# A hybrid state-space and attention block on eight cores: inverse norms in eight columns, state scans joined into four, an angle table built as a product, and first weights in halves

## The chip, the cores and the metric

The kernel runs on the 8 NeuronCores of one Trainium2 chip, the same program on every core. The metric is device microseconds of the slowest core, lower is better; the time of a kernel is the median of its runs. Each core has five engines with instruction streams of their own: TensorE (PE, with its weight loads listed as PEld), VectorE (DVE), ScalarE (ACT), GpSimd (POOL) and SyncE (SP), which here issues the DMA transfers. They wait for each other through semaphores that the kernel sets by hand.

## The reference

One transformer-like block on x of 1024 tokens by 1024 features, in float32:

```python
h = rms_norm(x, g_pre_mix);  proj = h @ w_in
u_ssm, qkv_dsa, qkv_fox, f_logit = split(proj)
y_ssm = s5_mixer(u_ssm, ...)        # 16 groups x 64 complex states: h[t] = abar * h[t-1] + bbar u[t]
                                    # y = Re(C h) + d*u ; gelu ; gated by sigmoid(g @ w_glu + b_glu)
y_dsa = dilated_attention(...)      # 6 heads, union of windows (128,1) (512,4) (2048,16)
y_fox = forgetting_attention(...)   # 6 heads, causal, bias = cumulated log sigmoid(f_logit)
x = x + rms_norm(concat(rms_norm of the three) @ w_out)
x = x + rms_norm((silu(gate) * up) @ w_down)          # d_ff = 2816
```

`rms_norm` divides a token's row by the root of its mean square.

## The kernel before, in words

Each core computes 128 of the 1024 output rows and recomputes for itself what it needs of the keys, values and states of earlier tokens. Float32 products are made of three TensorE products of a rounded part and a rest (`three`, L1325 to L1327): for each operand ScalarE copies the rounded part (`..._hi`) and VectorE or GpSimd subtracts it to get the rest (`..._lo`). The order of all work on each engine is the order in which the code is written; nothing is scheduled by a tool.

The first 130 us, which the change touches, go so:

- **Input.** SyncE loads x transposed in 8 parts (`xt`), the weights of the state mixer (`u_raw`), then the first query weights (`qw_raw`, 1536 KB) and the first value weights (`slot_raw`, 1560 KB). ScalarE splits and squares, VectorE makes the rests and adds the squares up into `rb`, TensorE multiplies (`ps<-op,uh`).
- **Inverse norms.** Two TensorE products with a matrix of ones (L1342) sum the squares over partitions, so that the sum of every token stands in every partition, 128x1024. VectorE scales it (`rv`, L814), ScalarE takes logarithm and exponential (L477, L480), and VectorE refines the root by four operations of 128x1024 (`rt`, `rb`). `rb` scales what has tokens along the free dimension. `rn` has the same numbers with tokens along partitions: VectorE takes them out of `rb` with the identity, 8 times (L832).
- **Queries and values.** `queries` (24 products of 384 columns), then `dilated_values(i)` for six tiles of tokens (24 products of 390 columns each). After a tile, `value_high` (ACT) and `value_low` (DVE) move it out of PSUM. The tiles are put between the steps of the state mixer as filling.
- **State mixer.** `ud` is the input scaled by `rb`. VectorE builds `mt` from the powers of abar; TensorE transposes `ud`, `ug`, `two`, `mt`; 64 small products (L1433) give 96 sums over 8 tokens per state for the earlier tokens, 64 more (L1447) the inputs of the core's own 128 tokens. `turned_back` multiplies by an angle table (`e8` for the 96, `e1` for the 128) so that the recurrence has a real decay; `scans` then runs one `tensor_tensor_scan` for each of 8 state groups and each of the real and imaginary parts, 16 of 96 columns and 16 of 128, the second lot starting from `start`. The result is turned forward again (`hs`) and multiplied by the output matrix `cc` (L1556, `y5`). GpSimd builds the tables `e8`, then `cc`, then `e1`, by doubling.
- **Keys and scores.** `keys(n, b)` are 24 products for half b of head pair n; VectorE scales them (`key_evac`, `kf<-ps,rb`), ScalarE and GpSimd split them. `scores(0)`, `row_max(0)` and the loop over 6 pairs follow, then the output projection and the feed-forward part with its 74 weight panels.

## Time and profile before

| | |
|---|---|
| median of 3 runs | 396.12 us (395.6 to 396.84) |
| the profiled execution | 395.13 us |
| its span on the slowest core (core 7) | 393.3 us |
| spans of the eight cores | 390.4 to 393.3 us |
| busy share of the span | PE 90%, DVE 73%, ACT 49%, POOL 51% |
| chain that ended last, by engine | PE 62%, DVE 23%, DMA 5%, issue 3%, SPq 3%, ACT 2% |

The span runs from the first to the last instruction of the core; the execution's time is 1.8 us longer and 1.0 us below the median of the runs. Shares of busy time are averages over stages with different limits, so they don't say what a stage waits for.

### The profile page before, as it was taken

The numbers are of one execution on the slowest core, as the hardware profiler recorded it, in microseconds if no ns is written. First come the engines' busy times: TensorE is split into PE (matmuls) and PEld (weight loads), VectorE is DVE, ScalarE is ACT, GpSimd is POOL, SyncE is SP. The second block draws the span as 40 slices with busy tenths as digits, with TensorE's granted clock in tenths as the row PEclk, the third lists the DMA queues.
The fourth block names the chain that finished last, engine by engine and source line by source line (L and its number), as shares of the span: only waits on it lengthen the run. The fifth ranks groups of instructions, "written<-read, shape, count | busy, mean of one in ns | idle before, by whom it ended". The sixth has DMA issues, their size and how long they took to land.

```text
span 393.3 us, 5106 instructions; the slowest of 8 cores (390.4 to 393.3 us)
## 1 busy us (share of the span) xinstructions
PE 355.8 (90%) x1868; PEld 307.6 (78%) x1868; DVE 285.4 (73%) x378; ACT 192.3 (49%) x300; POOL 198.8 (51%) x212
## 2 busy tenths in 40 slices
PE   5798998999669999999999999786599999999993
PEld 4585997997559979878999888665388888888882
DVE  5696999499999668574211156869868888888863
ACT  6685645110105653735111237764478566666632
POOL 5899999992233611443000103487345566666660
PEclk9988898999978799999999999898698888888897
DMA  7995200002611400753000574476549999999921
GB/s 189 247 286 169 102 2 0 2 2 63 207 55 54 160 2 24 202 205 105 3 2 0 170 268 152 167 252 222 157 162 252 333 328 310 327 321 333 317 48 54
DMA packets 18414, 61.51 MB, mean 156 GB/s; under 512 B 2120, under 2 KB 4168, under 8 KB 18132
## 3 DMA queue, kind: packets, MB, share of 16 engines
q1 hardware_dynamic: 18388, 61.18, 49.5%
q8 instruction: 15, 0.25, 0.3%
q14 instruction: 11, 0.09, 0.1%
HBM read 60.62 MB, written 0.55 MB: 156 GB/s over the span
## 4 chain that ended last, share of the span: by engine, by line
PE 62%; DVE 23%; DMA 5%; issue 3%; SPq 3%; ACT 2%; DVEq 0%; ACTq 0%
PE ps L1325 18%; PE ps L1326 17%; PE ps L1327 17%; DMA qw_raw<-w_q 5%; DVE zz L887 4%; DVE tm L749 3%; PE ps L1517 2%; PE ps L1504 2%; SPq L378 2%; DVE mb L749 1%; DVE hn L749 1%; DVE zz L749 1%; DVE slot_lo L749 1%; DVE tm L832 1%; DVE hn L1126 1%
## 5 line engine op out<-in xcount | busy, mean ns | idle before, releaser
L1176 POOL TENSOR_TENSOR split_a<-panel_raw,split_a 128x1024 fp32r<-128x1024 f32 x12 | 33.1, 2764 | 45.1 <-ACT split_a L601 45.1
L1176 POOL TENSOR_TENSOR k_lo<-kf,k_hi 128x512 fp32r<-128x512 f32 (+2 forms) x11 | 14.2, 1295 | 81.8 <-ACT k_hi L511 81.8
L1325 PE MATMUL ps<-op_hi,kw_hi 128*128 128x512 f32 (+2 forms) x96 | 38.0, 395 | 5.4 <-DVE kf L749 3.6
L1325 PE MATMUL ps<-slot_hi,op_hi 128*128 128x384 f32 (+1 forms) x120 | 41.3, 344 | 0.0
L1326 PE MATMUL ps<-slot_lo,op_hi 128*128 128x384 f32 (+1 forms) x120 | 40.7, 339 | 0.0
L1327 PE MATMUL ps<-slot_hi,op_lo 128*128 128x384 f32 (+1 forms) x120 | 40.6, 339 | 0.0
L749 DVE TENSOR_TENSOR split_a<-panel_raw,split_a 128x1024 fp32r<-128x1024 f32 x20 | 36.4, 1826 | 4.8 <-ACT split_a L601 4.6
L1326 PE MATMUL ps<-op_lo,kw_hi 128*128 128x512 f32 (+2 forms) x96 | 36.4, 379 | 0.0
L1327 PE MATMUL ps<-op_hi,kw_lo 128*128 128x512 f32 (+2 forms) x96 | 36.4, 379 | 0.0
L601 ACT ACTIVATE split_a<-panel_raw 128x1024 fp32r<-128x1024 f32 x32 | 32.6, 1051 | 0.0
L838 DVE SCALAR_TENSOR_TENSOR vs<-ps,rn,vs 128x384 fp32r<-128x384 f32 x14 | 8.6, 616 | 29.1 <-ACT vs L487 29.0
L511 ACT ACTIVATE k_hi<-kf 128x512 fp32r<-128x512 f32 (+2 forms) x12 | 6.7, 561 | 44.2 <-DVE kf L749 44.2
L1325 PEld LDWEIGHTS ps<-op_hi,kw_hi 128*128 128x128 f32 x96 | 20.0, 208 | 8.7 <-issue 5.9
L1176 POOL TENSOR_TENSOR split_c<-panel_raw,split_c 128x1024 fp32r<-128x1024 f32 x7 | 21.1, 3018 | 9.5 <-ACT split_c L601 9.5
L1325 PEld LDWEIGHTS ps<-slot_hi,op_hi 128*128 128x128 f32 x120 | 22.6, 188 | 0.1
L1326 PEld LDWEIGHTS ps<-slot_lo,op_hi 128*128 128x128 f32 x120 | 22.7, 189 | 0.0
L1327 PEld LDWEIGHTS ps<-slot_hi,op_lo 128*128 128x128 f32 x120 | 22.6, 188 | 0.0
L1327 PEld LDWEIGHTS ps<-op_hi,kw_lo 128*128 128x128 f32 x96 | 19.9, 207 | 2.6
L1326 PEld LDWEIGHTS ps<-op_lo,kw_hi 128*128 128x128 f32 x96 | 20.1, 209 | 2.1
L487 ACT ACTIVATE vs<-ps,rn 128x384 fp32r<-128x384 f32 x14 | 8.2, 584 | 26.7 <-PE ps L1327 26.7
L553 ACT ACTIVATE pr<-ps,nm 128x704 f32<-128x704 f32 (+1 forms) x12 | 11.8, 983 | 18.6 <-DVE nm L964 18.6
L749 DVE TENSOR_TENSOR split_c<-panel_raw,split_c 128x1024 fp32r<-128x1024 f32 x9 | 19.5, 2180 | 1.4 <-ACT split_c L601 1.4
(312 smaller groups left out, 1068.5 us busy)
## 6 DMA issues: line engine op xcount, KB each, us to landing
panel_raw<-w_panels SPq DMA_DIRECT2D x56, 512.0 KB, 6.1
raw_h<-w_panels SPq DMA_DIRECT2D x9, 512.0 KB, 6.1
raw_e<-w_panels SPq DMA_DIRECT2D x9, 512.0 KB, 6.3
xt<-x_t SPq DMA_DIRECT2D x8, 512.0 KB, 11.7
kw_raw<-w_k SPq DMA_DIRECT2D x6, 512.0 KB, 3.8
fb<-cum_scratch SPq DMA_DIRECT2D x6, 512.0 KB, 5.2
slot_raw<-w_vd SPq DMA_DIRECT2D x1, 1560.0 KB, 23.6
qw_raw<-w_q SPq DMA_DIRECT2D x1, 1536.0 KB, 20.7
```

The lines of the kernel that those rows point to most:

```text
L378: sync.dma_start(xt[:, k, :], x_t[:, k, :]).then_inc(x_in[k], 16)
L487: act.activation(vs[:, m, :, 0:DH], ps[:, bank, 0:ATT_W].rearrange("p (h d) -> p h d", d=DH), ACT.Copy, scale=rn[:, m:m + 1]).then_inc(v_h ...
L553: act.activation(pr[:, cols], two_banks(SCORE_BANK[u])[:, at], ACT.Exp, scale=-1.0, bias=nm[:, u:u + 1], accum_out=den[:, u:u + 1]).then_i ...
L601: act.activation(panel(i)[0], raw(i), ACT.Copy).then_inc(panel_high, 1)
L749: return dve.tensor_tensor(out, a, b, op)
L838: dve.scalar_tensor_tensor(out=vs[:, m, :, DH:2 * DH], in0=ps[:, bank, 0:ATT_W].rearrange("p (h d) -> p h d", d=DH), scalar=rn[:, m:m + 1] ...
L887: ins = dve.tensor_tensor_scan(out=zz[:, r, j, 0:n], data0=sp[:, decay, j:j + 1].to_broadcast((P, n)), data1=zz[:, r, j, 0:n], initial=0.0 ...
L1176: return pool.tensor_tensor(out, a, b, op)
L1325: pe.matmul(out, w_hi, x_hi, start=first, stop=False)
L1326: pe.matmul(out, w_hi, x_lo, start=False, stop=False)
L1327: return pe.matmul(out, w_lo, x_hi, start=False, stop=last)
L1504: last = pe.transpose(ps[:, 4 + b, tok(m % 4)], pr[:, tok(m)], ident[:])
```

## The change

Four edits, with reordering around them:

1. The sum of squares comes out of TensorE as 8 columns (tokens along partitions), so `rv`, logarithm, exponential and refinement work on 128x8 (`rs`), and the result is `rn`. `rb` is got back by a product of ones with `diag` (the identity times `rn`, 128x1024), copied from PSUM by ScalarE. The 8 extractions of L832 are gone.
2. Query weights and first value weights are loaded, rounded and split in halves (`KH`), with the spreading product between the two halves of `queries`.
3. `scans` becomes `scan`: one instruction over all 8 groups of a part, with a full table of decays (`decay8`, `decay2`, made by ScalarE) whose first column of each group is 0; `start` is added into the first column of `zz` instead.
4. `e1` is built by GpSimd up to 4 columns, and the other 124 as the product of those 4 with columns of `e8` (three rounds of six operations). `cc` is filled by ScalarE.

Tile 1 of the values no longer comes before the transposes of `ud`; tiles 1 and 2 are cut in halves as filling, and tiles 4 and 5 come after the products L1447. SyncE waits for `e1` too before it loads `lnc`.

```diff
             for k in range(KT):
                 if k == KT - 1:
                     pe.wait_ge(sq_added, KT - 1)
-                    for h in range(2):
-                        last = pe.matmul(ps[:, 4 + h, :], ones_f[:], rb[:, half(h)], start=True, stop=True)
+                    for m in range(NT):
+                        last = pe.matmul(ps[:, 4, m:m + 1], rb[:, tok(m)], ones_f[:, 0:1], start=True, stop=True)
...
             pe.wait_ge(w_split, 1)
-            queries(qw_hi, qw_lo)
+            queries(qw_hi, qw_lo, range(KT // 2))
+            pe.wait_ge(diag_done, 1)
+            for h in range(2):
+                last = pe.matmul(ps[:, 4 + h, :], ones_f[:], diag[:, 4 * h:4 * h + 4, :].rearrange("p m n -> p (m n)"),
+                                 start=True, stop=True)
+            last.then_inc(rb_mm, 1)
+            pe.wait_ge(w_split, 2)
+            queries(qw_hi, qw_lo, range(KT // 2, KT))
             dilated_values(0)
-            dilated_values(1)
...
-            dilated_values(2, range(KT // 2))
+            dilated_values(1, range(KT // 2))
...
-            dilated_values(3)
+            dilated_values(2, range(KT // 2))
...
-            dilated_values(4)
-            dilated_values(5)
+            dilated_values(2, range(KT // 2, KT))
+            dilated_values(3)
...
+            dilated_values(4)
+            dilated_values(5)
+
             def keys(n, b, ks=range(KT)):
...
+            query_weight_low(0)
             dve.wait_ge(sq_mm, 1)
-            dve.tensor_scalar(rv[:], two_banks(4), 1.0 / D, EPS, ALU.mult, ALU.add).then_inc(rb_step, 1)
-            dve.wait_ge(w_high, 2)
-            tt(slot_lo[:], slot_raw[:], slot_hi[:].bitcast(f32), ALU.subtract).then_inc(w_split, 1)
+            dve.tensor_scalar(rs[:, 0, :], ps[:, 4, 0:NT], 1.0 / D, EPS, ALU.mult, ALU.add).then_inc(rb_step, 1)
+            query_weight_low(1)
             dve.wait_ge(rb_step, 2)
...
+            tt(rn[:], rs[:, 1, :], rs[:, 2, :], ALU.mult).then_inc(rn_done, 1)
+            dve.wait_ge(rn_done, 1)
+            dve.wait_ge(ident_set, 1)
+            tt(diag[:], ident[:].unsqueeze(1).to_broadcast((P, NT, P)), rn[:].unsqueeze(2).to_broadcast((P, NT, P)),
+               ALU.mult).then_inc(diag_done, 1)
...
+            act.wait_ge(rb_mm, 1)
+            act.activation(rb[:], two_banks(4), ACT.Copy).then_inc(rb_done, 1)
...
+            def decay_table(table, decay):
+
+                rate = q(decay).unsqueeze(2)
+                act.activation(table[:, :, 0:1], rate, ACT.Copy, scale=0.0)
+                act.activation(table[:, :, 1:], rate.to_broadcast((P, NJ, table.shape[2] - 1)), ACT.Copy)
...
+            value_high(0, 2, VD_BANK[2])
+            value_high(0, 3, VD_BANK[3])
+            act.wait_ge(s5_dve, S5_DVE["start_done"] + 1)
+            decay_table(decay2, DEC2)
             value_high(0, 4, VD_BANK[4])
...
+            def scan(z, r, decay):
+
+                row = z[:, r].rearrange("p j c -> p (j c)")
+                return dve.tensor_tensor_scan(out=row, data0=decay[:].rearrange("p j c -> p (j c)"), data1=row,
+                                              initial=0.0, op0=ALU.mult, op1=ALU.add)
...
+            pool.wait_ge(q_mm, 1)
+            e1_re, e1_im = (by_turn(e1[:, r]) for r in range(2))
+            at_once = ATT_W // (NJ * near)
+            for at in range(1, P // near, at_once):
...
+                tt(e1_re[:, :, there], near_re, far_re, ALU.mult)
+                tt(s1, near_im, far_im, ALU.mult)
+                tt(e1_im[:, :, there], near_re, far_im, ALU.mult)
+                link(tt(s2, near_im, far_re, ALU.mult))
+                tt(e1_re[:, :, there], e1_re[:, :, there], s1, ALU.subtract)
+                link(tt(e1_im[:, :, there], e1_im[:, :, there], s2, ALU.add))
```

VectorE between the query weights and the scaled inputs `ud`, before (`qw`, `slot` are the weights, `rv`, `rt`, `rb` the norms):

```order
L749 TENSOR_TENSOR qw_lo<-qw_raw,qw_hi 128x3072 [waits w_high]
L814 TENSOR_SCALAR rv<-ps 128x1024 [waits sq_mm]
L749 TENSOR_TENSOR slot_lo<-slot_raw,slot_hi 128x3120 [waits w_high]
L749 TENSOR_TENSOR rt<-rb 128x1024 [waits rb_step]
L749 TENSOR_TENSOR rt<-rt,rv 128x1024 [waits dve_chain]
L820 TENSOR_SCALAR rt<-rt 128x1024 [waits dve_chain]
L749 TENSOR_TENSOR rb<-rb,rt 128x1024 [waits dve_chain]
L749 TENSOR_TENSOR ud<-ps,rb 128x2x320 [waits sq_done,u_mm,rb_done]
```

The same place on VectorE of the changed kernel (`rs` holds the steps of the root, `diag` goes to TensorE):

```order
L780 TENSOR_TENSOR qw_lo<-qw_raw,qw_hi 128x1536 [waits w_high]
L848 TENSOR_SCALAR rs<-ps 128x8 [waits sq_mm]
L780 TENSOR_TENSOR qw_lo<-qw_raw,qw_hi 128x1536 [waits w_high]
L780 TENSOR_TENSOR rs<-rs 128x8 [waits rb_step]
L780 TENSOR_TENSOR rs<-rs 128x8 [waits dve_chain]
L853 TENSOR_SCALAR rs<-rs 128x8 [waits dve_chain]
L780 TENSOR_TENSOR rn<-rs 128x8 [waits dve_chain]
L780 TENSOR_TENSOR diag<-ident,rn 128x1024 [waits ident_set,rn_done]
L780 TENSOR_TENSOR slot_lo<-slot_raw,slot_hi 128x1560 [waits w_high] x2
L780 TENSOR_TENSOR ud<-ps,rb 128x2x320 [waits sq_done,u_mm,rb_done]
```

The norms shrank to 8 columns and moved ahead of the value weights; `ud` now waits for ScalarE's copy of `rb`.

VectorE from the own tokens' turning to the forward turning, before (`kf` are the scaled keys, the rows of L887 the scans):

```order
L749 TENSOR_TENSOR zz<-tm 128x1024 [waits dve_chain]
L749 TENSOR_TENSOR kf<-ps,rb 128x448 [waits k_mm,dve_chain]
L887 SCALAR_TENSOR_TENSOR zz<-sp,start,zz 128x128 x8
L749 TENSOR_TENSOR kf<-ps,rb 128x256 [waits k_low,k_mm,dve_chain]
L887 SCALAR_TENSOR_TENSOR zz<-sp,start,zz 128x128 x8
L749 TENSOR_TENSOR tm<-zz,e 128x1024 [waits dve_chain]
L749 TENSOR_TENSOR tm<-zz,e 128x1024
L749 TENSOR_TENSOR hs<-tm 128x1024 [waits dve_chain]
L749 TENSOR_TENSOR kf<-ps,rb 128x448 [waits k_low,k_mm,dve_chain]
```

There in the changed kernel (`vs` is the rest of value tile 5, L922 the joined scans):

```order
L780 TENSOR_TENSOR zz<-tm 128x1024 [waits dve_chain]
L780 TENSOR_TENSOR zz<-zz,start 128x16 [waits dve_chain]
L874 SCALAR_TENSOR_TENSOR vs<-ps,rn,vs 128x6x64 [waits v_high,dve_chain]
L922 SCALAR_TENSOR_TENSOR zz<-decay,zz 128x1024
L780 TENSOR_TENSOR kf<-ps,rb 128x448 [waits k_mm]
L922 SCALAR_TENSOR_TENSOR zz<-decay,zz 128x1024
L780 TENSOR_TENSOR tm<-zz,e 128x1024 [waits dve_chain]
L780 TENSOR_TENSOR tm<-zz,e 128x1024
L780 TENSOR_TENSOR hs<-tm 128x1024 [waits dve_chain]
L780 TENSOR_TENSOR kf<-ps,rb 128x256 [waits k_low,k_mm,dve_chain]
```

Sixteen scans became two, the rest of value tile 5 moved from before the table `start` to behind the own tokens' turning, and each key half comes one place later.

## Rows read from the trace of the kernel before

**Rows 1.** Chain that ended last, 33 to 64 us: start us, us, engine tile line
```profile
33.42 2.78 ACT qw_hi L471
36.23 3.39 DVE qw_lo L749
...
48.67 2.48 DVE ud L749 x4
...
54.86 2.48 DVE mb L749 x2
...
63.45 0.48 DVE q_lo L845
```

**Rows 2.** The same chain, 73 to 116 us
```profile
73.25 2.82 PE ps L1433 x64
76.09 1.83 DVE tm L749 x2
...
93.74 2.37 DVE tm L749 x2
...
115.43 0.64 DVE kf L749
```

**Rows 3.** Timeline of TensorE: start us, us, instruction, [idle time before it, what ended it]
```profile
32.56 2.39 PE L1342 MATMUL ps<-rb,ones_f 128*128 128x512 f32 x4
...
39.67 0.45 PE L1325 MATMUL ps<-qw_hi,op_hi 128*128 128x384 f32 x1 [1.74 <-DVE qw_lo L749]
...
64.06 0.63 PE L1407 MATMUL ps<-ident,two 128*128 128x128 f32 x4 [1.91 <-DVE q_lo L845]
...
91.75 0.28 PE L1325 MATMUL ps<-op_hi,slot_hi 128*6 128x256 f32 x1 [0.48 <-DVE vs L838]
...
99.95 0.44 PE L1325 MATMUL ps<-op_hi,kw_hi 128*128 128x448 f32 x1 [1.74 <-DVEq L881]
107.45 0.38 PE L1325 MATMUL ps<-k_hi,q_hi 64*128 64x256 f32 x1 [1.57 <-POOL k_lo L1176]
116.20 0.71 PE L1325 MATMUL ps<-op_hi,kw_hi 128*128 128x448 f32 x1 [3.58 <-DVE kf L749]
```

**Rows 4.** Stretches: busy us (count) of PE, PEld, DVE, ACT, POOL, granted clock, DMA, GB/s
```profile
22.00:36.00 14.00, 13.95 (x49) 10.29 (x49) 10.51 (x10) 8.91 (x8) 12.98 (x26) 0.81 0.88 255
40.00:44.00 4.00, 4.00 (x16) 4.00 (x15) 4.00 (x2) 3.96 (x4) 3.92 (x5) 0.60 0.50 202
75.97:84.83 8.86, 8.86 (x57) 8.61 (x59) 8.49 (x12) 0.74 (x2) 8.47 (x18) 1.00 0.00 0
86.11:91.27 5.16, 5.16 (x28) 4.43 (x24) 5.12 (x11) 0.00 (x0) 4.92 (x11) 1.00 0.01 3
107.99:112.62 4.63, 4.63 (x25) 4.34 (x24) 4.60 (x6) 0.00 (x0) 1.96 (x1) 0.63 0.01 4
122.60:126.25 3.65, 3.65 (x34) 3.61 (x32) 3.28 (x5) 3.65 (x6) 2.06 (x1) 0.99 0.24 91
150.00:245.00 95.00, 94.34 (x525) 83.49 (x525) 42.07 (x78) 34.92 (x68) 17.63 (x10) 1.00 0.37 117
```

**Rows 5.** Timeline of VectorE, the scans
```profile
82.56 8.47 DVE L887 TENSOR_TENSOR_SCAN zz<-sp,zz 128x96 f32<-128x96 f32 x16
...
101.69 3.96 DVE L887 TENSOR_TENSOR_SCAN zz<-sp,start,zz 128x128 f32<-128x128 f32 x8
...
106.03 5.72 DVE L887 TENSOR_TENSOR_SCAN zz<-sp,start,zz 128x128 f32<-128x128 f32 x8
```

**Rows 6.** All instructions of line 1018: ns min/median/max, first and last start us
```profile
L1018 DVE TENSOR_TENSOR_SCAN fz<-vld,fz x1: 2278/2278/2278, 153.3 to 153.3; 6x1024 f32<-6x1024 f32 x1
```

**Rows 7.** Timeline of GpSimd, the angle tables
```profile
54.97 1.27 POOL L1176 TENSOR_TENSOR ya<-e,wp 128x64 f32<-128x64 f32 x1
...
58.82 0.60 POOL L1176 TENSOR_TENSOR e<-e,ya 128x64 f32<-128x64 f32 x2
...
76.43 0.51 POOL L1176 TENSOR_TENSOR e<-e,wp 128x192 f32<-128x192 f32 x1
```

More of the change, by code:

```diff
@@ L89 @@
 S5_DVE = before(ud_done=2, mt_done=1, xp_used=1, start_done=1, xo_used=1, h_done=1, y5_sum=1, glu_sum=1, y5_gated=1, y5_scaled=1)
-S5_POOL = before(bb_set=1, e8_done=1, cc_set=1, e1_done=1)
+S5_POOL = before(bb_set=1, e8_done=1, e1_done=1)
 NORMS = before(ssm=1, dsa=1, fox=1, z=2, x2=2, o=2)
@@ L181, in block_kernel @@
                     [("qw_hi", [P, KT, ATT_W], f32r), ("qw_raw", [P, KT, ATT_W], f32)],
+                    [("decay8", [P, NJ, NC], f32)], [("decay2", [P, NJ, P], f32), ("turn_tmp", [P, ATT_W], f32)],
                     [("skip", 12 * KB, None), ("qw_lo", [P, KT, ATT_W], f32r)],
@@ L222, in block_kernel @@
         hid_hi_t, hid_lo_t, hid = (rC[n] for n in ("hid_hi_t", "hid_lo_t", "hid"))
-        sq, e1, e8, two, mt, rv, rt, hs, fz, lnc, vld, fb, mix_row, xo, xu, hn, post_row, ffn_row, xo_g, zo = (
-            rD[n] for n in ("sq", "e1", "e8", "two", "mt", "rv", "rt", "hs", "fz", "lnc", "vld",
+        decay8, decay2, turn_tmp, zz8 = (rC[n] for n in ("decay8", "decay2", "turn_tmp", "zz8"))
+        sq, e1, e8, two, mt, diag, hs, fz, lnc, vld, fb, mix_row, xo, xu, hn, post_row, ffn_row, xo_g, zo = (
+            rD[n] for n in ("sq", "e1", "e8", "two", "mt", "diag", "hs", "fz", "lnc", "vld",
                             "fb", "mix_row", "xo", "xu", "hn", "post_row", "ffn_row", "xo_g", "zo"))
@@ L259, in block_kernel @@
         ud_c = ud[:].rearrange("p k (c t) -> p k t c", t=TS)
-        VD_BANK = [4 + i % 3 for i in range(DIL_TILES)]
+        VD_BANK = [(6, 4, 5)[i % 3] for i in range(DIL_TILES)]
         SCORE_BANK = [2] * (UNITS - 1) + [0]
         VF_BANK = [(0, 1, 7)[m % 3] for m in range(NT)]
+        KH = (slice(0, KT // 2), slice(KT // 2, KT))
         def input_parts(k):
@@ L516, in _ @@
             query_copy(0)
+            decay_table(decay8, RHO)
             value_high(0, 0, VD_BANK[0])
@@ L828, in _ @@
                 tt(ud[:, n, FAR:], two_banks(2 * n)[:, FAR:], rb[:, FAR:], ALU.mult).then_inc(s5_dve, 1)
-            dve.wait_ge(ident_set, 1)
-            for m in range(NT):
-                ins = dve.tensor_tensor_reduce(out=tm[:, 0, m, :], in0=rb[:, tok(m)], in1=ident[:], scale=1.0, scalar=0.0,
-                                               op0=ALU.mult, op1=ALU.add, accum_out=rn[:, m:m + 1])
-            ins.then_inc(rn_done, 1)
             def value_low(n, i, bank):
@@ L936, in key_evac @@
                 tt(kf[:, 0:cols.stop - cols.start], key_psum(n, b), rb[:, cols], ALU.mult).then_inc(k_evac, 1)
+            scan(zz, 0, decay2)
             key_evac(0, 0)
-            scans(DEC2, P, start, range(1))
-            key_evac(0, 1)
-            scans(DEC2, P, start, range(1, 2))
+            link(scan(zz, 1, decay2))
             tt(tm[:, 0], zz[:, 0], e1[:, 0], ALU.mult)
@@ L1275, in table, with by_turn @@
                     have, b = have + whole, b + 1
-                pool.sem_inc(s5_pool, 1)
             table(e8, 3, ST)
-            output_blocks()
-            table(e1, 1, P)
+            pool.sem_inc(s5_pool, 1)
+            near = TS // 2
+            table(e1, 1, near)
+            def by_turn(a):
+                return a.rearrange("p j (a b) -> p j a b", b=near)
+            pool.wait_ge(q_mm, 1)
+            e1_re, e1_im = (by_turn(e1[:, r]) for r in range(2))
+            at_once = ATT_W // (NJ * near)
+            for at in range(1, P // near, at_once):
+                new = min(at_once, P // near - at)
+                shape = (P, NJ, new, near)
+                near_re, near_im = (e1[:, r, :, 0:near].unsqueeze(2).to_broadcast(shape) for r in range(2))
+                far_re, far_im = (e8[:, r, :, at:at + new].unsqueeze(3).to_broadcast(shape) for r in range(2))
+                s1, s2 = (by_turn(a[:, 0:NJ * new * near].rearrange("p (j c) -> p j c", j=NJ)) for a in (ya, turn_tmp))
+                there = slice(at, at + new)
+                tt(e1_re[:, :, there], near_re, far_re, ALU.mult)
[4 more added lines that the diff above has]
+                link(tt(e1_im[:, :, there], e1_im[:, :, there], s2, ALU.add))
+            pool.sem_inc(s5_pool, 1)
             def key_low(n, b):
@@ L1351, in _, with queries @@
             last.then_inc(u_mm, 1)
-            def queries(w_hi, w_lo):
-                for k in range(KT):
+            def queries(w_hi, w_lo, ks=range(KT)):
+                for k in ks:
                     last = three(ps[:, 7, 0:ATT_W], op_hi[:, k, OWN], op_lo[:, k, OWN], w_hi[:, k, 0:ATT_W],
                                  w_lo[:, k, 0:ATT_W], k == 0, k == KT - 1)
-                last.then_inc(q_mm, 1)
+                if ks[-1] == KT - 1:
+                    last.then_inc(q_mm, 1)
             def queries_transposed(n):
@@ L1400, in _ @@
                 last.then_inc(s5_pe, 1)
-            dilated_values(2, range(KT // 2, KT))
+            dilated_values(1, range(KT // 2, KT))
             pe.wait_ge(s5_dve, S5_DVE["mt_done"] + 1)
```

119 lines of the change are left out of this document (63 added, 56 removed).

## The prediction, made before the changed kernel ran

> **What bounds the kernel now.** I read the chain that ended last first, then TensorE's timeline for what it waited for, then the stretches by engine. TensorE is busy for 90% of the span, and from 150 to 245 us it works for 94.3 of 95 us [rows 4]. Earlier it does stand still: between 37.9 us (end of the mixer's input products) and 126.25 us (end of the output products) it stands still six times, for 1.74, 1.91, 0.48, 1.74, 1.57 and 3.58 us [rows 3], 11.0 us together. The reader should look at what ended these waits: VectorE each time but one, and GpSimd's wait was for a key that VectorE had scaled late. The chain agrees: from 36 to 64 us and from 76 to 116 us it is a line of VectorE work [rows 1, 2]. So in this stretch VectorE's chain sets the time, and what it loses can be won back only until TensorE has no more gaps. A second price hangs on the waits: after the one that ends at 39.67 the granted clock is 0.60 over 40 to 44 us, and after the one that ends at 107.45 it is 0.63 [rows 4], a mix of the 2.4 and 1.2 GHz levels, while it is 1.00 over 75.97 to 84.83, where TensorE never rested. Lost: 4.0 x 0.40 = 1.6 us and 4.63 x 0.37 = 1.7 us. The keys at 116.20 start slowly in the same way (0.71 us for the first product against 0.44 at 99.95 [rows 3]); I put 1.5 us there. Together 4.8 us.
>
> **Norms in 8 columns and the halves.** The two big products of the squares took 2.39 us [rows 3]. Eight products with one column replace them, bounded by 0 and by 2.39 us; the nearest row is the 16 products of the same 128x128 stationary size with 32 columns, 3.65 us [rows 4], so 0.23 each: 1.8 us. The input products then end near 37.4. On VectorE the query weights land at 33.4 as before, the second half is rounded in 1.4 and subtracted in 1.7 us (halves of 2.78 and 3.39 [rows 1]): 36.5. Four steps on 8 columns, about 0.2 each as an estimate, and `diag`, one 128x1024 operation at 1.24 (the pair took 2.48 [rows 1]), end at 38.7; the value weights' rests, 3.4, at 42.1. TensorE has the first half of the queries ready at 37.4 and needs 2.2 us for it (24 products of a tile take 4.43 [rows 4]), so it finds `diag` ready at 39.6. The spreading product is 2.4 us (the row of the squares again, same shape), new on TensorE. Second half 44.2, tile 0 48.6. ScalarE copies `rb` by 43.1 (2.78 us for 3072 columns, so about 1 us), VectorE scales `ud` in 2.48 and goes through `mt` to `q_lo`, 63.93 - 54.86 = 9.1 us [rows 1], ending at 54.7. TensorE, with transposes and one tile in halves, comes to the transposes of `two` at about 56.6, where VectorE has been ready for 2 us. Before that was 64.06 [rows 3]. Of these 7.5 us, 4.4 are a value tile put off, not saved.
>
> **To the 64 products of L1433.** From 64.06 to 76.07 [rows 2, 3] stood 12.0 us with a whole tile in them; now half a tile, and no wait ahead of it: about 9.4, so they end at 66.0.
>
> **The joined scans.** The 32 scans took 8.47 + 3.96 + 5.72 = 18.15 us [rows 5]. No row has a joined one, but one of 1024 columns with a full table as first operand took 2.28 us [rows 6], on 6 partitions, which I take as the price on 128. Two of 768 and two of 1024 are then 3.5 + 4.6 = 8.1 us. Bounds: the best of the split ones, 3.96/1024 = 3.9 ns a column, would give 13.9 us, the worst, 5.6 ns, 20; below 2.2 ns there is no row. From 66.0 VectorE needs 6.5 us for turning and a value rest (76.09 to 82.56 [rows 2, 5]), 3.5 for scans, 2.7 for `start` and a value rest (91.03 to 93.74), 0.2 for its new product: 78.9. Here the change adds a wait: ScalarE's copy of tile 4 now stands behind `decay2`, which waits for `start`. Table 1.2, copy 0.9, rest 0.6: 81.6 us, with VectorE idle for 2.7 of it.
>
> **The second table.** `e8` ended at 59.4 [rows 7] and I leave it there: `cc` goes to ScalarE, and VectorE's load ahead of it changes little. Four columns of `e1` in twelve short operations are 3 us. The rounds are 12 operations of 384 columns and 6 of 224. 192 columns took 0.51 [rows 7], so 384 is between 0.8 and 1.02 (twice the row), 224 about 0.6: 13.2 to 15.8. Beside VectorE's operations with two SBUF operands GpSimd stalls: 64 columns took 1.27 us in the stretch where VectorE built `mt` [rows 7]. The two scans of 1.75 fall into this stretch, another 3.5. Sum: 79 to 82. I take 82, just behind VectorE.
>
> The Trainium skill (GPSIMD Engine Reference, Specifications) says that GpSimd's SBUF interfaces are shared with VectorE, with contention when a VectorE instruction has two SBUF inputs. This rule speaks against longer scans, and the 1.27 us agree with it; without it the table would end at 78.5 and cost nothing.
>
> **What is late next.** Own tokens' turning is 7.4 us (93.74 to 101.69, less a key's 0.6 [rows 2, 5]); with 0.2 for `start` and 0.6 for the rest of value tile 5 VectorE is at 90.2. TensorE from 66.0: one and a half tiles 6.6, L1447 1.4, two tiles 8.9, first keys 5.2 [rows 4], so 88.1. It then needs the rest of tile 5 and waits 2.1 us: the old 0.48 grows, and I put 1.5 us of slow clock behind it. Behind that wait VectorE runs scan, key, scan, 3.6, key, 4.6, key: 104.6. TensorE wants the third of these keys at 106.8: 6.5 us for the forget gate and a key half (91.75 to 98.21), 5.9 for keys and half the scores (99.95 to 105.88 [rows 3]), about 4.2 for the other half and the short keys at full clock; so the 3.58 us wait goes, with 2.2 us to spare; the waits of 1.74 and 1.57 go too. SyncE waits for `e1` ahead of `lnc` and, behind it, the second query weights; before, both stood behind `start`, which ended just ahead of 93.74 [rows 2], so nothing gets later. The smaller ScalarE work (`cc`, `decay8`, table load) lies beside TensorE's products and costs nothing unless it delays `rb` past 43; each us there would move `q_lo` by one, with 2 us to spare.
>
> **Sum.** Gone: 11.0 of waits and 4.8 of slow clock. Added: 2.39 + 1.8 - 2.39 = 1.8 of products, 2.1 of waiting, 1.5 of slow clock. Gain 10.4 us. By the walk TensorE ends the output products at 90.2 + 6.5 + 5.9 + 4.2 + 5.2 (keys) + 3.65 + 1.5 = 117.1 instead of 126.25 [rows 4]: 9.1 us. I take the middle, 9.8. Everything later, 268.9 us of the profiled 395.13 us, follows from TensorE and its own waits, so it moves along. 395.13 - 9.8 = 385.3; the median of the runs lies 1.0 above the profiled execution, so 386.3 us.
>
> **Rivals.** (A) *GpSimd becomes the bound.* If the four-dimensional patterns cost half as much again, or more of VectorE's operations stall it, `e1` ends at 88 and TensorE waits 5 us more: 391 us (388.5 to 394). For it: the 1.27 us. Against: a 192-column operation ran at 0.51 at 76.43, while VectorE turned the earlier tokens from 76.09 on [rows 2, 7]. (B) *VectorE is early.* The last wait and its slow clock vanish: another 3.6 us, 382.5. Against: ScalarE's `decay2` stands in that line. (C) *The joined scans don't pay.* At 5.6 ns a column they cost 20 us; VectorE's line is 5 us later at tile 5 and 12 at the third key: 395 us, the change undone. (D) *Slower: the clock.* Over 22 to 36 us the granted clock was 0.81 with TensorE busy throughout [rows 4]. If a denser stretch from 38 to 117 fell to that, 79 us x (1/0.81 - 1) = 18 us would be lost: 404 us; it decides from 43 us at 0.81. Against: 150 to 245 us, as busy, ran at 1.00 [rows 4].
>
> On (D) the Trainium skill (TensorE: Matmul & The Clock Gate, Part 1, Seeing it yourself) describes a limiter that takes a die to 13/16 of the clock while three or more of its cores load TensorE. By it 404 would be the forecast; 150 to 245 us disagrees here, 22 to 36 us agrees.
>
> **How the numbers follow.** Forecast as above, 383.5 to 389: 0.62. A 0.17, B 0.10, C 0.05, D 0.05, the rest 0.01 near no change. The range takes the forecast's case, most of A and half of B: 382.0 to 392.0. This kernel's measurement tells about 0.3% (1.2 us) from no change. Faster: 0.62 + 0.17 + 0.10 and half of C, 0.91; same 0.04; slower 0.05.
>
> **What would show it.** The transposes of `two` near 57 us with no wait for `q_lo`; no wait ahead of the queries; L1433's products ending near 66; four scans of 1.7 to 2.3 us; one wait of some 2 us for the rest of value tile 5 near 88; output products ending near 117. The prediction is wrong if scans of 1024 cost far over 2.3 us, if `e1` comes after 85, if the clock in 45 to 117 is below 0.9 on average, or if the loop after 126 us turns out to wait for something that didn't move, most likely a weight transfer.

## The result: faster, by less than half of the forecast

The changed kernel takes 391.60 us (median of 4 runs, 391.16 to 391.92), the kernel before 395.92 us on the same chip (4 runs, 395.6 to 396.84): ratio 0.9881, 95% interval 0.9869 to 0.9894. The forecast was 386.3 us. The time lies inside the range given and the direction is right, but the gain is 4.3 us where 9.8 were forecast, and 5.3 us over the forecast's time have to be found. In all comparisons runs in which one die had a lower clock are left out; where too few remain there is no ratio, and in the traces of such executions only the undisturbed cores are read.

The profiled execution took 391.35 us. Its slowest core is core 7 again, with a span of 389.6 us. First VectorE's line on that core, from the turning of the earlier tokens on; it answers to [rows 2, 5] (columns: start us, us, engine, line, operation, out<-in and shape; in brackets the idle time before it and what ended it):

```profile
68.08 1.82 DVE L780 TENSOR_TENSOR tm<-ps,e 128x768 f32<-128x768 f32 x2 [3.51 <-PE ps L1489]
69.94 1.42 DVE L780 TENSOR_TENSOR zz<-tm 128x768 f32<-128x768 f32 x1
...
75.05 4.18 DVE L922 TENSOR_TENSOR_SCAN zz<-decay,zz 128x768 f32<-128x768 f32 x2
79.27 0.62 DVE L874 SCALAR_TENSOR_TENSOR vs<-ps,rn,vs 128x384 fp32r<-128x384 f32 x1
79.80 0.37 DVE L780 TENSOR_TENSOR tm<-zz,e 128x8 f32<-128x8 f32 x2
80.20 0.53 DVE L780 TENSOR_TENSOR scr<-tm 128x8 f32<-128x8 f32 x1
...
82.45 0.63 DVE L780 TENSOR_TENSOR start<-sp 128x8 f32<-128x8 f32 x1
...
84.03 0.17 DVE L780 TENSOR_TENSOR start<-start,sp 128x16 f32<-128x16 f32 x1
86.10 0.62 DVE L874 SCALAR_TENSOR_TENSOR vs<-ps,rn,vs 128x384 fp32r<-128x384 f32 x1 [1.90 <-ACT vs L509]
86.63 2.34 DVE L780 TENSOR_TENSOR tm<-ps,e 128x1024 f32<-128x1024 f32 x2
...
94.25 0.62 DVE L874 SCALAR_TENSOR_TENSOR vs<-ps,rn,vs 128x384 fp32r<-128x384 f32 x1
94.79 2.28 DVE L922 TENSOR_TENSOR_SCAN zz<-decay,zz 128x1024 f32<-128x1024 f32 x1
```

The joined scans pay: 2.28 us for 1024 columns, as forecast. But the two of 768 take 4.18 us together instead of 3.5, and the small operations that make `start` run from 79.80 to 84.20, 4.4 us. In the kernel before these began at 91.61 and took 1.9 us (without the one new product, 0.2):

```profile
91.61 0.25 DVE L749 TENSOR_TENSOR tm<-zz,e 128x8 f32<-128x8 f32 x2
...
92.88 0.17 DVE L749 TENSOR_TENSOR start<-sp 128x8 f32<-128x8 f32 x1
...
93.36 0.17 DVE L749 TENSOR_TENSOR start<-sp 128x8 f32<-128x8 f32 x1
```

GpSimd's second table had ended there at 91.29, just ahead of them; its last row:

```profile
90.37 0.92 POOL L1176 TENSOR_TENSOR e<-e,ya 128x128 f32<-128x128 f32 x2
```

In the changed kernel the table runs beside the small operations, as the timeline of GpSimd on the same core shows (same columns; [rows 7] before):

```profile
75.26 2.36 POOL L1212 TENSOR_TENSOR e<-e,ya 128x384 f32<-128x384 f32 x1
77.58 2.48 POOL L1212 TENSOR_TENSOR e<-e,turn_tmp 128x384 f32<-128x384 f32 x1
80.13 0.57 POOL L1212 TENSOR_TENSOR e<-e 128x224 f32<-128x224 f32 x1
...
83.02 0.66 POOL L1212 TENSOR_TENSOR e<-e,turn_tmp 128x224 f32<-128x224 f32 x1
```

The two operations beside the joined scans took 2.36 and 2.48 us; the same two operations of the first round, at 68.54 and 69.52, took 1.02 each. Both engines pay. The table ends at 83.68, not far from the forecast's 82.

TensorE's timeline of the same core, to be read against [rows 3]:

```profile
33.66 2.54 PE L1390 MATMUL ps<-ones_f,rb 128*128 128x1 f32 x16
...
59.82 0.60 PE L1463 MATMUL ps<-ident,two 128*128 128x128 f32 x4
...
65.11 2.86 PE L1489 MATMUL ps<-ut,mb 128*64 128x96 f32 x64
...
94.93 0.38 PE L1373 MATMUL ps<-op_hi,slot_hi 128*6 128x256 f32 x1 [5.28 <-DVE vs L874]
...
121.11 0.61 PE L1615 MATMUL ps<-cc,hs 128*128 128x32 f32 x2
```

Six waits have become one, but it is 5.28 us instead of 2.1; on the other cores 6.1 to 7.2. The output products end at 121.72 on core 7 (126.25 before); the median over the cores went from 125.9 (124.0 to 127.4) to 120.0 (119.1 to 121.7). Last the stretches, as in [rows 4] (busy us and count by engine, then the granted clock, the DMA share and GB/s):

```profile
36.00:42.00 6.00, 6.00 (x16) 4.84 (x17) 5.63 (x9) 4.11 (x8) 5.79 (x9) 0.50 0.03 12
42.00:60.00 18.00, 18.00 (x112) 16.75 (x111) 14.55 (x15) 9.38 (x21) 17.30 (x28) 0.99 0.17 60
94.00:101.00 7.00, 6.07 (x32) 3.85 (x33) 6.90 (x6) 0.58 (x1) 2.44 (x1) 0.55 0.00 0
121.72:127.00 5.28, 5.28 (x23) 4.92 (x23) 2.88 (x6) 2.07 (x5) 1.09 (x1) 0.50 0.65 202
150.00:245.00 95.00, 91.92 (x514) 81.41 (x513) 42.71 (x80) 36.02 (x67) 18.12 (x9) 0.99 0.35 118
```

At 0.50 TensorE has the lower of its two levels, 1.2 GHz. It has it right behind the eight products of one column (the trace lists each as two, hence x16), on core 7 for 6 us, and it comes close behind the wait that ended at 94.93 (0.55). Behind the output products it has it too, but so it did in the kernel before, where the 5.28 us from 126.25 on also ran at 0.50. The first is not everywhere: over 34 to 42 us cores 0, 3, 6 and 7 had 0.55 to 0.92, cores 1, 2, 4 and 5 had 1.00.

### The profile page after: what moved, and what is told of

It reads as the page before. It is cut to its first block, busy times and chain, and to the rows that moved or that the text cites. A ratio compares the mean times of both kernels' runs of the same rounds, so it can differ in the third digit from the quotient of the medians.

```text
span 389.6 us, 5077 instructions; the slowest of 8 cores (384.4 to 389.6 us)
## 1 busy us (share of the span) xinstructions
PE 357.8 (92%) x1884; PEld 309.5 (79%) x1884; DVE 272.2 (70%) x339; ACT 194.3 (50%) x311; POOL 194.0 (50%) x178
## 2 busy tenths in 40 slices
DMA packets 18701, 61.50 MB, mean 158 GB/s; under 512 B 2152, under 2 KB 4200, under 8 KB 18676
## 4 chain that ended last, share of the span: by engine, by line
PE 72%; DVE 15%; issue 5%; DMA 3%; ACT 3%; SPq 1%; DVEq 0%; ACTq 0%
PE ps L1373 21%; PE ps L1374 20%; PE ps L1375 20%; DMA u_raw<-w_u 3%; PE ps L1576 2%; DVE tm L780 2%; PE ps L1563 2%; DVE rb L780 2%; DVE zz L780 1%; DVE hn L780 1%; DVE hn L1162 1%; DVE zz L922 1%; PE ps L1489 1%; PE ps L1748 1%; ACT slot_hi L608 1%
## 5 line engine op out<-in xcount | busy, mean ns | idle before, releaser
L1212 POOL TENSOR_TENSOR k_lo<-kf,k_hi 128x512 fp32r<-128x512 f32 (+2 forms) x11 | 16.8, 1530 | 85.7 <-ACT k_hi L533 85.7
L1373 PE MATMUL ps<-op_hi,kw_hi 128*128 128x512 f32 (+2 forms) x96 | 36.1, 376 | 0.1
L1374 PE MATMUL ps<-op_lo,kw_hi 128*128 128x512 f32 (+2 forms) x96 | 35.0, 365 | 0.0
L1375 PE MATMUL ps<-op_hi,kw_lo 128*128 128x512 f32 (+2 forms) x96 | 35.0, 364 | 0.0
L1373 PEld LDWEIGHTS ps<-op_hi,kw_hi 128*128 128x128 f32 x96 | 18.7, 195 | 2.7 <-POOL kw_lo L1212 0.2
L1375 PEld LDWEIGHTS ps<-op_hi,kw_lo 128*128 128x128 f32 x96 | 18.6, 194 | 2.5
L780 DVE TENSOR_TENSOR pt<-ps,pt 128x512 fp32r<-128x512 f32 (+1 forms) x24 | 14.3, 619 | 8.8 <-ACT pt L593 8.6
L755 ACT ACTIVATE hid_hi_t<-ps 128x256 fp32r<-128x256 f32 x11 | 4.2, 385 | 32.3 <-PE ps L1748 32.3
```

Of the source, the lines that this page charges most:

```text
L755: act.activation(hid_hi_t[:, j % 3], ps[:, 2 + j % 2, 0:CW].rearrange("p (k n) -> p k n", n=P), ACT.Copy).then_inc(hid_high, 1)
L780: return dve.tensor_tensor(out, a, b, op)
L1212: return pool.tensor_tensor(out, a, b, op)
L1373: pe.matmul(out, w_hi, x_hi, start=first, stop=False)
L1374: pe.matmul(out, w_hi, x_lo, start=False, stop=False)
L1375: return pe.matmul(out, w_lo, x_hi, start=False, stop=last)
```

## The experiments

Two theories to begin with. *Order*: what is queued on VectorE's line behind the late own turning (value rest 5, the keys) sets the time. *Clock*: the slow clock behind the one-column sums is the loss. (In the expectations, "Theory T" is that VectorE's line as a whole is the bound, "Rival R" in the first two that one place in it is at fault.) Out of the first runs came a third. *GpSimd*: its second table, now beside VectorE's line, slows that line and then ends too late itself; the rival to it was that VectorE's line is simply long (*VectorE*). Three groups of four kernels ran, each group on a chip of its own beside the kernel before, so ratios are to be compared and not microseconds. To compare groups I use the end of the output products (median of the eight cores), which needs no later clock.

**Value rest 5 earlier.** The rest of value tile 5 is taken before the own tokens' turning.

```diff
             value_low(0, 4, VD_BANK[4])
+            value_low(0, 5, VD_BANK[5])
...
-            value_low(0, 5, VD_BANK[5])
```

> The changed kernel, with the rest of value tile 5 made ahead of the own tokens' turning instead of behind it. In the changed kernel TensorE waits 5.28 us for that rest at 89.65 us. Theory T (VectorE's line as a whole is still the bound up to the output products): this wait falls below 1 us, but a new wait of 4 to 6 us appears at the second half of scores(0), for the split of key half (0,1), and the time falls by at most 1.5 us, to 390 to 391.6. Rival R (only the place of this one rest is at fault): no new wait, the 5.28 us and the 2.4 us of slow clock behind it come back, 384 to 386.

Ratio 0.983 (0.9768 to 0.9893), no better than the change within these intervals. The output products end at 120.2, as before. TensorE's timeline on core 7 (all its waits from 84 to 118 us):

```profile
100.83 0.43 PE L1373 MATMUL ps<-k_hi,q_hi 64*128 64x448 f32 x1 [1.87 <-POOL k_lo L1212]
106.38 0.58 PE L1373 MATMUL ps<-k_hi,q_hi 64*128 64x256 f32 x1 [4.72 <-POOL k_lo L1212]
```

The wait of 5.28 is gone, and 6.6 us of waiting for keys stand in its place: those keys are scaled on the same VectorE line, and GpSimd splits them only then. A wait at the end of a late line is not the loss, only where it shows.

**The keys' second half first on TensorE.** `keys(0, 1)` moves ahead of the wait for the value rests, and its own wait, for the bank it writes, drops from six rests to four.

```diff
-                        pe.wait_ge(v_split, DIL_TILES)
+                        pe.wait_ge(v_split, 4)
...
             keys(0, 0)
+            keys(0, 1)
 
             pe.wait_ge(v_split, DIL_TILES)
...
             last.then_inc(f_mm, 1)
-            keys(0, 1)
             keys(1, 0)
```

> The changed kernel, with the products keys(0,1) ahead of the forget gate's, waiting for the rests of value tiles 0 to 3 alone, which own that bank. 3.1 us of TensorE work go into the wait for tile 5. Theory T: the wait shrinks to about 2 us, the clock behind it stays at 1.00 or nearly so, but the split of key half (0,1) is no earlier, so part comes back as a wait at scores(0): 389 to 390.5. Rival R: 3.1 us and the slow clock come back whole, 386 to 387.5.

Ratio 0.9866 (0.9783 to 0.9949); output products at 119.4. On core 7 TensorE waits 3.86 us for the rest, then 0.84 for a key's rest and 1.70 for a scaled key. This is worth about half a microsecond at the output products, less than the intervals tell.

**The line in another order.** Value rest 5 early as above, the second key scaled inside the first half of the forward turning and the third ahead of its second half, and TensorE's short third keys ahead of the first scores.

```diff
-            link(tt(hs[:, 0], tm[:, 0], tm[:, 1], ALU.subtract))
             key_evac(0, 1)
+            link(tt(hs[:, 0], tm[:, 0], tm[:, 1], ALU.subtract))
+            key_evac(1, 0)
...
             keys(1, 0)
-            scores(0)
             keys(1, 1)
+            scores(0)
```

> The changed kernel with three reorderings: the rest of value tile 5 ahead of the own tokens' turning; on VectorE key halves (0,1) and (1,0) inside the first forward turning instead of behind its first and second half; on TensorE keys(1,1) ahead of scores(0). VectorE's total work is the same, but what TensorE waits for comes first. Theory T: TensorE runs from 84 us to the output products with waits of 2 us or less in sum, these end near 116 instead of 121.7, and the time is 385 to 387. Rival R (TensorE bound by its own work): no better than rest5_early.

Ratio 0.9751 (0.9679 to 0.9824). Output products at 116.9, three us earlier than the change; about 4 us of waiting for GpSimd's part of the keys is left. The order is worth something, but VectorE's second turning still begins at 84.9 to 87.1 us here, as in the change. That start is what nobody had moved.

**Sums of 128 columns.** The sums of squares as 8 products of 128 columns instead of one.

```diff
-                        last = pe.matmul(ps[:, 4, m:m + 1], rb[:, tok(m)], ones_f[:, 0:1], start=True, stop=True)
+                        last = pe.matmul(ps[:, 4 + m // 4, tok(m % 4)], rb[:, tok(m)], ones_f[:], start=True, stop=True)
```

> The changed kernel with 128 columns of ones instead of one in the eight products that sum the squares; the sums and what is done with them are the same. Theory C (the one-column products let the clock fall to 0.50 from 34 to 42 us on cores 0, 3 and 7 of the profiled execution): the granted clock stays above 0.8 there on all cores, the products themselves take 3.3 us instead of 2.5, and the input products end near 40 instead of 41.5 on core 7. Since other cores kept the clock and began the forget gate only 1.3 to 1.9 us earlier, the time falls by 0 to 1.5 us, 390 to 391.6. Rival (this clock is what the forecast lost): 387.5 to 388.5.

Ratio 0.9788 (0.9724 to 0.9853). The edit did what it was meant to: over 34 to 42 us the granted clock is 1.00 on all eight cores, and the eight products take 1.95 to 2.05 us (1.84 to 2.54 with one column). The input products end at 38.8 (median; 39.4 in the change), the prefix products at 62.4 to 66.1, and yet the output products end at 120.0 as in the change. So the clock behind the sums does not set the time. The core with the earliest prefix products, 62.39 us on core 5, shows in VectorE's timeline why an earlier front is not passed on:

```profile
62.12 0.42 DVE L780 TENSOR_TENSOR e<-e,wp 128x256 f32<-128x256 f32 x1 [6.28 <-POOLq L1305]
```

VectorE stood still for 6.28 us for GpSimd's first table, and its `start` later took 6.8 us. In these four kernels and the change the second turning begins between 84.5 and 88.0 us, although the prefix products end anywhere from 62 to 68. That pointed to GpSimd.

**The change once more,** beside the next three.

> The changed kernel itself, once more, beside the three below. Both theories: 1.0 to 1.5% under the kernel before, and on every core VectorE's second turning (1024 columns) begins at 84.5 to 86.7 us whether the prefix products ended at 64 or at 68 us. GpSimd theory: that is because the second table ends at 83.3 to 84.3 us and the small operations that make the starting state run beside it, at 4 to 6 us instead of 2. VectorE theory: it is because the joined scans (4.2 us for the pair of 768 columns' worth of each, 3.5 forecast) and the small operations are simply long.

Ratio 0.9844 (0.9783 to 0.9905). Second turning at 84.7 to 87.1, `start` in 5.2 to 6.3 us, output products at 119.9.

**A short second table.** Four of the six operations of each of GpSimd's three rounds are left out, so the table holds other values; the rest of the work is the same.

```diff
                 tt(e1_re[:, :, there], near_re, far_re, ALU.mult)
-                tt(s1, near_im, far_im, ALU.mult)
-                tt(e1_im[:, :, there], near_re, far_im, ALU.mult)
-                link(tt(s2, near_im, far_re, ALU.mult))
-                tt(e1_re[:, :, there], e1_re[:, :, there], s1, ALU.subtract)
-                link(tt(e1_im[:, :, there], e1_im[:, :, there], s2, ALU.add))
+                link(tt(e1_im[:, :, there], near_re, far_im, ALU.mult))
```

> Each of the three rounds of GpSimd's second angle table keeps 2 of its 6 operations (two of the four products and both sums are left out, so the second table's values are other ones); everything else stays. GpSimd theory: the table ends near 70 us instead of 83.7, the small operations take 2.0 to 2.4 us instead of 4.2 to 6.3, the second turning begins 17 to 17.5 us after the end of the prefix products on each core (81.5 to 85 us instead of 84.5 to 86.7), the output products end 1.3 to 3 us earlier, and the time falls by 1.5 to 3 us against the changed kernel. VectorE theory: the small operations keep their length, the second turning begins where it did, and the time moves by less than 0.5 us.

Ratio 0.9615 (0.9551 to 0.9678), output products at 115.2, 4.7 us before those of the change: more than expected. Core 2 of this run has its prefix products done at 67.94 us, core 7 of the change at 67.97, so the two lines can be laid side by side. VectorE's timeline:

```profile
69.91 0.96 DVE L780 TENSOR_TENSOR zz<-tm 128x768 f32<-128x768 f32 x1
...
74.41 3.40 DVE L922 TENSOR_TENSOR_SCAN zz<-decay,zz 128x768 f32<-128x768 f32 x2
...
78.37 0.26 DVE L780 TENSOR_TENSOR tm<-zz,e 128x8 f32<-128x8 f32 x2
78.66 0.18 DVE L780 TENSOR_TENSOR scr<-tm 128x8 f32<-128x8 f32 x1
...
80.14 0.17 DVE L780 TENSOR_TENSOR start<-sp 128x8 f32<-128x8 f32 x1
...
82.94 2.35 DVE L780 TENSOR_TENSOR tm<-ps,e 128x1024 f32<-128x1024 f32 x2
```

With GpSimd done at 69.7 the same instructions take 0.96 instead of 1.42, 3.40 instead of 4.18, and 0.17 to 0.26 instead of 0.37 to 0.66. The second turning begins at 82.94 instead of 86.63. The theory *VectorE* falls: its line is not long by itself. What did not change is as telling: the products that take one operand from PSUM (`tm<-ps,e`) are 1.82 us a pair in both.

**Value copies ahead of the second decay table** on ScalarE.

```diff
-            act.wait_ge(s5_dve, S5_DVE["start_done"] + 1)
-            decay_table(decay2, DEC2)
             value_high(0, 4, VD_BANK[4])
             value_high(0, 5, VD_BANK[5])
+            act.wait_ge(s5_dve, S5_DVE["start_done"] + 1)
+            decay_table(decay2, DEC2).then_inc(decay_set, 1)
...
+            dve.wait_ge(decay_set, 1)
             scan(zz, 0, decay2)
```

> On ScalarE the copies of value tiles 4 and 5 stand ahead of the second decay table, which waits for the starting state; VectorE's second scans wait for that table by a semaphore of their own. GpSimd theory: the wait of VectorE for the copy of tile 4 (1.9 us) goes, and in its place stands a wait for GpSimd's table on the cores with early prefix products; the second turning begins at 83.5 to 84.5 us on all cores instead of 84.5 to 86.7, the output products end 1 to 2 us earlier, the time falls by 0.8 to 2 us. VectorE theory: the second turning begins 0.6 us after the starting state, as early as 82.7 us where that ends at 82.1, with no wait for GpSimd.

There is no ratio, so the time itself is not compared; of its trace I read cores 2, 3, 6 and 7. Second turning at 83.6 to 85.3, output products at 117.5 to 119.1: 1.4 us earlier than the change. Core 3, VectorE's timeline:

```profile
82.54 0.62 DVE L875 SCALAR_TENSOR_TENSOR vs<-ps,rn,vs 128x384 fp32r<-128x384 f32 x1
83.64 2.36 DVE L781 TENSOR_TENSOR tm<-ps,e 128x1024 f32<-128x1024 f32 x2 [0.48 <-POOLq L1330]
```

The wait for ScalarE (1.90 us in the change) is gone; on this core, whose prefix products end first (64.41), a wait for GpSimd's table, 0.48 us, comes in its place, as that theory said. On cores 2, 6 and 7 the second turning follows `start` within 0.7 us. So the table is a limit in two ways: while it runs it slows VectorE, and where VectorE is early it ends last.

**The second table by doubling,** as in the kernel before, in the changed kernel.

```diff
-            table(e1, 1, near)
+            table(e1, 1, P)
...
-            for at in range(1, P // near, at_once):
+            for at in ():
```

> The second angle table is made by doubling again, as in the kernel before (the part of the change that made it a product is undone); the rest of the change stays. GpSimd theory: the table takes some 27 us instead of 22 and ends at 87.5 to 90 us, the second turning begins there, the starting state's operations still run at 4 us or more, the output products end 3 to 5 us later than with the product, and the time rises by 3 to 5 us. VectorE theory: the second turning waits for the table only beyond 86.7 us, so the time rises by 0.8 to 3 us.

Ratio 0.9884 (0.9827 to 0.9941). The table ends at 88.9 to 89.4, the second turning begins there on all cores, and the output products end at 123.4 and 124.0 on cores 2 and 3, which I read, 3.3 and 3.7 us later than on the same cores of the change beside it. `start` takes 3.1 and 3.9 us there, less than the 4 or more that I expected: the price beside this table, whose operations have 192 columns and less, is smaller. On core 3 VectorE waits for it:

```profile
80.90 0.62 DVE L874 SCALAR_TENSOR_TENSOR vs<-ps,rn,vs 128x384 fp32r<-128x384 f32 x1 [1.90 <-ACT vs L509]
88.96 2.36 DVE L780 TENSOR_TENSOR tm<-ps,e 128x1024 f32<-128x1024 f32 x2 [7.45 <-POOLq L1328]
```

Without edit 4 more than half of the change's gain at the output products (5.9 us) is gone: the faster front had made GpSimd the limit, which in the kernel before it was not.

**The scans split again.** The joined scans are cut into 16 of 96 and 16 of 128 columns; the decay tables and the adding of `start` into `zz` stay, so edit 3 is undone in part.

```diff
-                row = z[:, r].rearrange("p j c -> p (j c)")
-                return dve.tensor_tensor_scan(out=row, data0=decay[:].rearrange("p j c -> p (j c)"), data1=row,
-                                              initial=0.0, op0=ALU.mult, op1=ALU.add)
+                for j in range(NJ):
+                    ins = dve.tensor_tensor_scan(out=z[:, r, j], data0=decay[:, j], data1=z[:, r, j],
+                                                 initial=0.0, op0=ALU.mult, op1=ALU.add)
+                return ins
```

> The four joined scans are cut again into 16 of 96 columns and 16 of 128 (that part of the change is undone), the rest stays. The second set adds about 5 us to VectorE's line behind the second turning (9.7 us in the rows of before, 4.6 joined), and nothing hides it: output products 5 us later at least. The first set adds 4.3 us ahead of the starting state; GpSimd theory: part of that is hidden, because the starting state then runs after GpSimd's table has ended (83.7 us) and takes 2 us again, so the second turning begins 1.5 to 3 us later and the output products end 6 to 8 us later than in the changed kernel. Without any hiding it would be 9 us or more.

Ratio 0.9933 (0.992 to 0.9946); output products at 122.5, 2.5 us later than in the change. I had expected 6 to 8. VectorE's timeline on core 7:

```profile
74.63 8.65 DVE L922 TENSOR_TENSOR_SCAN zz<-decay,zz 128x96 f32<-128x96 f32 x16
...
83.85 0.25 DVE L780 TENSOR_TENSOR tm<-zz,e 128x8 f32<-128x8 f32 x2
...
96.58 2.62 DVE L922 TENSOR_TENSOR_SCAN zz<-decay,zz 128x128 f32<-128x128 f32 x8
...
99.64 3.52 DVE L922 TENSOR_TENSOR_SCAN zz<-decay,zz 128x128 f32<-128x128 f32 x8
```

Two things hide it. GpSimd's table ends at 81.6, 2.1 us earlier than beside joined scans, and `start`, now behind it, takes 2.1 us. And the short scans of 128 columns take 2.62 and 3.52 us a set, not the 3.96 and 5.72 of [rows 5]. GpSimd's timelines point at the same neighbour: in the kernel before, its splits of the keys and key weights ran beside those sets, 1.40 us beside the first, 0.76 and 2.37 us beside the second; here nothing runs beside the 2.62 and 1.20 us beside the 3.52. The instruction differs too (before, it took its decay from `sp` and its first value from `start`), and no run separates the two. So the forecast's 18.15 us for the split scans were read beside a neighbour too.

**Part of the first table to VectorE.** VectorE, which waits for the prefix products anyway, makes columns 32 to 63 of `e8`, so GpSimd begins `e1` 7 to 12 us earlier.

```diff
-            table(e8, 3, ST)
+            table(e8, 3, ST // 2)
...
+            tt(e8[:, 0, :, HALF8], e8[:, 0, :, 0:rest], h_re, ALU.mult)
+            tt(hs[:, 0, :, 0:rest], e8[:, 1, :, 0:rest], h_im, ALU.mult)
```

> VectorE makes columns 32 to 63 of the first angle table (6 operations more, 2.3 us) while it waits for the prefix products, GpSimd only columns 0 to 31; so GpSimd begins the second table some 7 us earlier, all values stay. GpSimd theory: the second table ends at 74 to 77.5 us, the two joined scans take 3.4 to 3.8 us together, the starting state 2.0 to 3 us, the second turning begins at 80 to 83.5 us (84.5 to 86.7 in the changed kernel), the output products end at 114 to 117.5 us instead of 119 to 121.7, and the time falls by 2.5 to 5 us against the changed kernel. VectorE theory: the added 2.3 us of VectorE make it no faster, perhaps slower by up to 2 us.

Ratio 0.9897 (0.9879 to 0.9915), output products at 120.5: nothing gained, a miss. GpSimd did end at 74.8 to 78.3, `start` did fall to 2.1 us and the scans mostly to 3.4. But now VectorE's operations on `e8` stand beside GpSimd's rounds. Core 4, VectorE's timeline:

```profile
61.96 1.06 DVE L780 TENSOR_TENSOR hs<-e,wp 128x256 f32<-128x256 f32 x1
62.95 1.23 DVE L780 TENSOR_TENSOR e<-e,wp 128x256 f32<-128x256 f32 x1
64.11 1.22 DVE L780 TENSOR_TENSOR hs<-e,wp 128x256 f32<-128x256 f32 x1
65.36 1.93 DVE L780 TENSOR_TENSOR e<-e,hs 128x256 f32<-128x256 f32 x2
...
73.05 1.82 DVE L780 TENSOR_TENSOR tm<-ps,e 128x768 f32<-128x768 f32 x2
```

These took 0.42 to 0.44 us each without that neighbour (the row of core 5 above); here nine of the twelve take 0.95 to 1.25, while GpSimd's operations beside them lose little (0.84 and 1.02 become 0.90 to 1.21). The twelve last from 61.50 to 73.0, and the turning, ready at 67.2, begins 6 us late. The price moved to other instructions of the same kind. The theory on the cause stands, my cure for it did not work.

**The order and the copies together.** The reordered line and the copies ahead of the decay table.

> The order of VectorE's line of the earlier run (value rest 5 early, third key before the second product, PE's third key ahead of the first scores) together with the copies ahead of the second decay table. GpSimd theory: the second turning begins at GpSimd's end plus 0.2 to 1.3 us, 83.8 to 85.5 us, the output products end at 115 to 117 us, about 1 us earlier than with the order alone; the waits that are left are for the split of the first key and of the third key weight on GpSimd.

Ratio 0.9748 (0.973 to 0.9766), 386.14 us against 396.24: faster than both kernels. Output products at 114.5 (112.7 to 117.2), 2.4 us earlier than with the order alone, where I expected about 1; the ratio (0.9751 there, on another chip) does not show that difference. TensorE's waits from 84 to 118 us on core 3:

```profile
101.82 0.38 PE L1375 MATMUL ps<-k_hi,q_hi 64*128 64x256 f32 x1 [0.62 <-POOL k_lo L1214]
104.12 0.47 PE L1375 MATMUL ps<-op_hi,kw_hi 128*128 128x448 f32 x1 [1.69 <-POOL kw_lo L1214]
```

**All of it with the early table.**

> The two runs above in one kernel. GpSimd theory: their gains add in the main, since the first moves the table and the second the work queued behind it: second turning at 79 to 82.5 us, output products at 110 to 114 us, time 6 to 9 us under the changed kernel (2.5 to 3.5% under the kernel before). If TensorE's own work becomes the limit of this stretch instead, the output products stay at 114 or later.

Ratio 0.9922 (0.9904 to 0.994), worse than the order and the copies alone. Output products at 120.7; only core 0, whose twelve operations on `e8` ran beside GpSimd's short ones of 8 and 16 columns and were not slowed (57.10 to 61.7), reached 110.5. On the others the turning began 4.7 to 6.3 us after the prefix products, tile 5 came late on TensorE, and the rest of it, early in VectorE's line, held up the second turning. The gains did not add.

## Why the prediction was wrong

The steps before the scans mostly held. On core 7 the waits at the queries, at `two`, at both keys and at the scores are gone. `two` is reached at 59.82 without a wait instead of 56.6, and L1489 (L1433 before) ends at 67.97 instead of 66.0 on core 7, 65.5 at the median. The late 2 us on core 7 come from the input products: 41.53 instead of 37.4. The last part of x landed 1.7 us later in this execution, the sums cost 2.54 us instead of 1.8 (1.84 to 2.25 on the other cores), and the low clock behind them was not foreseen; the run with 128 columns shows that this did not set the end.

**The step that failed is the one on the joined scans:** "From 66.0 VectorE needs 6.5 us for turning and a value rest (76.09 to 82.56 [rows 2, 5]), 3.5 for scans, 2.7 for `start` and a value rest (91.03 to 93.74), 0.2 for its new product: 78.9." I took those durations from [rows 2, 5], and the row of `start` was read where GpSimd's table had just ended. On core 7 the parts measured 7.1, 4.2 and 4.9 (the product with the last): 16.2 us instead of 12.9, 3.3 us more. On the other cores, whose prefix products end at 64.3 to 67.3, they take 17.0 to 18.1 us: an earlier front only puts more of them beside the table, so on the median core the prefix products are 0.5 us earlier than forecast and the second turning is still 3.6 us later. The forecast did price the two engines' contention, but on GpSimd alone (another 3.5 us for its table), though nothing in the row of 1.27 us [rows 7] says that only one side pays. The table with fewer operations shows the other side: there those parts are 6.5, 3.4 and 2.7.

The Trainium skill (GPSIMD Engine Reference, Specifications) says that GpSimd shares its SBUF interfaces with VectorE, and names VectorE's instructions with two SBUF inputs as those that contend. These runs agree, and show both directions: 0.17 became 0.43 to 0.63 on VectorE, 1.02 became 2.36 and 2.48 on GpSimd, and the products with a PSUM operand kept their 0.91. How the price falls depends on the pair: in the change the second scan of 1024 columns, at 97.50 on core 7, kept its 2.28 us while GpSimd's split of a key beside it took 2.44 instead of 1.15.

**The account of core 7.** Prefix products 2.0 us late, VectorE's line 3.3 us longer, 0.3 less for ScalarE's table and copies, 0.4 that the forecast already waited for GpSimd: the second turning begins at 86.63 instead of 82.0, 4.6 us late. The forget gate's products begin at 94.93 instead of 90.2. From there to the end of the output products are 26.8 us (26.9 forecast), so they end at 121.72 instead of 117.1, 4.6 late. The slow clock behind the wait (0.55 over 94 to 101) must have cost more than the 1.5 us priced, and the rest of the stretch less by as much; these two I did not measure apart. Behind the output products another 0.8 us were lost: 267.9 us to the end of the span, 267.05 before. The feed-forward products take 107.7 us instead of 106.8 there, and their first 12.85 us had a granted clock of 0.76 instead of 0.86. That everything later moves along was thus wrong by that much, and no experiment was made on it.

**The rivals.** (A), GpSimd becomes the bound, named 391 us and the right engine, but by another way: `e1` ended at 83.7 and not at 88, and cost VectorE more by running beside it than by ending late, so that its number fits is luck. The copies' run shows the late end too, as the next limit. What the prediction held against (A), the 0.51 us at 76.43, could not speak: VectorE's operations beside it read PSUM,

```profile
76.09 1.82 DVE L749 TENSOR_TENSOR tm<-ps,e 128x768 f32<-128x768 f32 x2 [1.78 <-PE ps L1433]
```

and beside the next one, `zz<-tm` at 77.95 with two SBUF operands, two GpSimd operations of 192 columns took 1.88 us, against 1.21 at 83.95. (B) VectorE early: no (its 382.5 should read 382.7, 386.3 less 3.6). (C) scans that don't pay: refuted by 2.28 us, though undoing them costs only 2.5 us at the output products. (D) a lasting lower clock: no; 45 to 117 us ran at 0.95 on core 7. On two of the other chips the feed-forward part ran at 0.98 to 1.00 and not at the 0.81 of core 7 here, which only moves the base.

## What to carry to other kernels

A duration read from a trace holds for its neighbour in that trace: before it goes into a sum, look at what the other engine does at the new place, here GpSimd beside VectorE's operations with two SBUF operands. When a chain gets faster, price the second chain that runs towards the same point, and price contention on both engines. Moving such work elsewhere beside the same neighbour moves the price with it; letting the neighbour run beside operations that read PSUM, which kept their time here, was not tried.
